# Decoder layer on eight cores: three more rooms for input weights, conv tiles not stored, MLP sends ahead of a copy, ten precast w_down tiles

**Trace summary.** How to read it: one execution, slowest core, us unless ns; L and a number is a source line. 1 busy time by engine, 2 the same in 40 slices (tenths; PEclk the granted TensorE clock), 3 DMA queues, 4 the chain that set the end, 5 groups by cost and what they waited for, 6 DMA issues and landing times.

```text
span 2926.5 us, 42349 instructions; the slowest of 8 cores (2906.1 to 2926.5 us)
## 1 busy us (share of the span) xinstructions
PE 2835.1 (97%) x13884; PEld 1334.0 (46%) x13884; DVE 1686.5 (58%) x2502; ACT 1074.2 (37%) x1887; POOL 134.7 (5%) x258
## 2 busy tenths in 40 slices
PE   6999999999999999999999999999999999899997
PEld 2454444444454444444444444444444444344446
DVE  6445455677775544565675544333346677866638
ACT  3233442333444522236665555555311113211133
POOL 0100000000000000000000000000000000000000
PEclk9999999999999999999999999999999999999999
DMA  7997557677957454748996686666888985985675
GB/s 176 204 184 134 99 107 181 130 161 204 268 127 123 83 102 87 155 85 170 202 215 142 131 187 130 130 130 130 159 154 158 173 161 124 259 191 100 131 159 173
DMA packets 189396, 447.62 MB, mean 153 GB/s; under 512 B 19968, under 2 KB 114432, under 8 KB 157568
## 3 DMA queue, kind: packets, MB, share of 16 engines
q0 software_dynamic: 35808, 268.45, 51.4%
q1 hardware_dynamic: 112624, 135.81, 16.2%
q10 hardware_dynamic: 40752, 40.65, 4.4%
HBM read 582.70 MB, written 93.85 MB: 231 GB/s over the span
## 4 chain that ended last, share of the span: by engine, by line
PE 86%; DMA 7%; DVE 3%; issue 2%; ACT 1%; SPq 0%; ACTq 0%; DVEq 0%; POOLq 0%; POOL 0%
PE pb L684 42%; PE pb L493 17%; PE pb L385 11%; PE pb L377 8%; PE pb L768 3%; PE pb L693 2%; DMA out<-rowH 2%; PE pb L397 1%; DMA tile<-w_in 1%; DMA rowH<-h_keep 1%; DMA hid_keep<-st 1%; PE pb L442 1%; DMA tile<-w_cv 1%; DMA wslot<-w_dn 1%; DMA f<-x 1%
## 5 line engine op out<-in xcount | busy, mean ns | idle before, releaser
L684 PE MATMUL pb<-rawH,wslot 128*128 128x512 f16 x1952 | 442.5, 379 | 11.1 <-ACT qp L1094 7.8
L1094 ACT ACTIVATE qp<-pb 128x512 f32<-128x512 f32 x342 | 203.0, 594 | 641.7 <-PE pb L684 637.2
L684 PE MATMUL pb<-rawU,wslot 128*128 128x512 f16 x1696 | 384.2, 379 | 0.0
L1223 DVE TENSOR_TENSOR qp<-qp,pb 128x512 f32<-128x512 f32 x192 | 131.9, 687 | 380.6 <-ACT qp L1094 238.7
L385 PE MATMUL pb<-u,tile 128*128 128x512 f16 x1344 | 297.3, 383 | 6.9 <-DMA tile<-w_in 6.9
L684 PEld LDWEIGHTS pb<-rawH,wslot 128*128 128x128 f16 x1952 | 190.3, 98 | 244.3 <-issue 18.5
L684 PEld LDWEIGHTS pb<-rawU,wslot 128*128 128x128 f16 x1696 | 166.0, 98 | 200.1 <-issue 0.2
L493 PE MATMUL pb<-u,tile 128*128 128x512 f16 x1024 | 234.7, 379 | 1.5 <-DVE tile L1437 1.4
L385 PEld LDWEIGHTS pb<-u,tile 128*128 128x128 f16 x1344 | 132.2, 99 | 167.7 <-issue 15.0
L1223 DVE TENSOR_TENSOR gq<-gq,pb 128x512 f32<-128x512 f32 x96 | 66.0, 688 | 242.5 <-ACT gq L953 121.6
L1223 DVE TENSOR_TENSOR f<-f,pb 128x512 f32<-128x512 f32 x185 | 126.8, 686 | 135.7 <-PE pb L684 91.9
(11 more groups left out here) (229 smaller groups left out, 3679.7 us busy)
## 6 DMA issues: line engine op xcount, KB each, us to landing
wslot<-w_up POOLq DMA_DIRECT2D x64, 1024.0 KB, 10.5
wslot<-w_dn POOLq DMA_DIRECT2D x56, 1024.0 KB, 11.0
tile<-w_in POOLq DMA_DIRECT2D x47, 1024.0 KB, 10.7
hid_keep<-st ACTq DMA_DIRECT2D x256, 128.0 KB, 7.4
tile<-w_o POOLq DMA_DIRECT2D x16, 1024.0 KB, 10.1
rawH<-hid_keep SPq DMA_DIRECT2D x16, 1024.0 KB, 25.6
rawU<-hid_keep SPq DMA_DIRECT2D x16, 1024.0 KB, 18.0
tile<-w_cv POOLq DMA_DIRECT2D x12, 1152.0 KB, 11.4
```

The lines of the kernel that those rows point to most:

```text
L684: inst = e.matmul(bk, lhsT=wslots[n % 3][:, blk, k, :], rhs=rhs[:, k, :], start=(start and k == 0), stop=(k == 7), skip_group_check=not start)
L1094: e.activation(out=qp[at % 6], in_=banks[3 * (n % 2) + src], func=AF.Copy).then_inc(act_done, T.up("act", "r%d" % (i + 1), n))
L1223: return e.tensor_tensor(out=out, in0=a, in1=b, op=ALU.add).then_inc(dve_done, T.up("dve", *step))
```

**Timings so far.**

| | before |
|---|---|
| median of 3 runs | 2936.26 us (2928.97 to 3172.01) |
| profiled execution | 2928.22 us |
| span of the slowest core (core 5) | 2926.5 us (cores 2906.1 to 2926.5) |
| PE busy | 2835.1 us, 97% |
| DVE busy | 1686.5 us, 58% |
| ACT busy | 1074.2 us, 37% |
| mean granted clock | 0.992 on core 5 |
| software DMA queue q0 | 268.45 MB, 51.4% of 16 engines |
| chain that ended last | PE 86%, DMA 7%, DVE 3%, issue 2% |

**Reference program.**

```python
u = rms_norm(h, g_pre_mix)
z_pool, v_conv, g_conv, gate_a, gate_b = split(u @ w_in)      # 1024, 1024, 1024, 2048, 2048 columns
y_a = causal_multiscale_pool(z_pool, w_grp, scale) @ w_pool_out
y_b = silu(layer_norm(causal_depthwise_conv31(v_conv * sigmoid(g_conv)))) @ w_conv_out
m = sigmoid(gate_a) * y_a + sigmoid(gate_b) * y_b
h = h + rms_norm(m @ w_o, g_post_mix)
u = rms_norm(h, g_pre_mlp)
f = square(relu(u @ w_up)) @ w_down                            # hidden width 8192
h = h + rms_norm(f, g_post_mlp)                                # meta tokens dropped
```

**Patch.** Tiles 4, 5, 6 and 11 of the first pass get room outside the four rooms: in the space of `F1`, of which the first half of raw x uses all until it is normalised, and in the upper half of `P0`. The other tiles of the front rotate through the four rooms. Three semaphores are added, and each tile's semaphore and wait counts come from tables. The loads of tiles 4 and 5 wait for `u`, that of tile 6 for a matmul group of z. A store to HBM is issued one tile later than before, only the nine v, g and z tiles are stored, and the second pass casts its conv tiles 0 to 3 from 32-bit. In the MLP the sends of hidden tiles 3 and 1 stand ahead of the copy for P6. Two more w_down tiles are cast ahead, for n = 104 and 105.

```diff
--- before.py
+++ after.py
@@ -88,10 +88,9 @@
     u2_d = nc.dram_tensor("u2_keep", [16, 128, TP], FP16, kind="Internal").ap()
     hid_d = nc.dram_tensor("hid_keep", [NPASS, 64, 128, TP], FP16, kind="Internal").ap()
 
-    w_dn16_d = nc.dram_tensor("w_dn16", [8, 128, 4096], FP16, kind="Internal").ap()
-
-    w16_d = [nc.dram_tensor(f"w16_{i}", [128, 4096 if i < 9 else 4608], FP16 if i < 9 else BF16, kind="Internal").ap()
-             for i in range(13)]
+    w_dn16_d = nc.dram_tensor("w_dn16", [10, 128, 4096], FP16, kind="Internal").ap()
+
+    w16_d = [nc.dram_tensor(f"w16_{i}", [128, 4096], FP16, kind="Internal").ap() for i in range(9)]
 
     cnt = [0]
 
@@ -233,13 +232,18 @@
 
         return kind in ("ga", "gb") or kind == "wo" and 0 < t < (8 if s == 0 else 7)
 
-    KEPT = [tile for tile in FRONT[0][3:] if tile[0] != "cv"] + [tile for tile in FRONT[0] if tile[0] == "cv"]
+    KEPT = [tile for tile in FRONT[0][3:] if tile[0] != "cv"]
+    EXTRA = {4: F1, 5: F1 + 20288, 6: P0 + 8192, 11: F1}
     tiles, tile_no = [], {}
     for s in range(NPASS):
         for n, (kind, t) in enumerate(FRONT[s] + MIX + WO):
             off = 9216 * (n % 4) if n < 16 else 12288 * ((n - 16) % 3)
             size = 9216 if kind == "cv" else 8192
             room_of = 12288 if quartered(kind, t, s) else size
+            if s == 0 and n in EXTRA:
+                off = EXTRA[n] - R0
+            elif s == 0 and 7 <= n < 16:
+                off = 9216 * ((n - 7) % 4 if n < 11 else (n - 12) % 4)
             over = max([i for i, old in enumerate(tiles) if old[0] < off + room_of and off < old[0] + old[2]], default=None)
             tile_no[kind, s, t] = len(tiles)
             bf = kind in ("cv", "po", "co") or s == 0 and (kind, t) in RAW
@@ -253,6 +257,20 @@
     last_over = [max(i for i, old in enumerate(tiles) if old[0] < 12288 * (n + 1) and 12288 * n < old[0] + old[2])
                  for n in range(3)]
 
+    tile_sem = [i % 4 for i in range(len(tiles))]
+    tile_sem[4:16] = [4, 5, 6, 0, 1, 2, 3, 4, 0, 1, 2, 3]
+    stored = [n for n in range(3, 16) if FRONT[0][n] in KEPT]
+
+    def next_over(n):
+        return min([i for i in range(n + 1, len(tiles)) if tiles[i][0] < tiles[n][0] + tiles[n][2]
+                    and tiles[n][0] < tiles[i][0] + tiles[i][2]], default=None)
+
+    def loads_to(i):
+        return 16 * sum(tile_sem[b] == tile_sem[i] for b in range(i + 1))
+
+    def stores_to(n):
+        return 16 * sum(tile_sem[b] == tile_sem[n] for b in stored if b <= n)
+
     def blocks(i):
         return tile_at[i].rearrange("p (b k c) -> p b k c", b=4, k=8)
 
@@ -269,8 +287,8 @@
 
     def quad_src(n):
         kind, s, q, t = quad(n)
-        if kind == "dn" and s == LAST and q == 0:
-            return w_dn16_d[t]
+        if 96 <= n < 106:
+            return w_dn16_d[n - 96]
         return (w_up_d if kind == "up" else w_dn_d)[8 * q + t]
 
     def quad_raw(n):
@@ -313,7 +331,7 @@
             return es.enter_context(nc.semaphore("s_" + name))
 
         mm_done, act_done, dve_done = semaphore("mm_done"), semaphore("act_done"), semaphore("dve_done")
-        tile_in = [semaphore(f"tile{i}") for i in range(4)]
+        tile_in = [semaphore(f"tile{i}") for i in range(7)]
         w_in = [semaphore(f"w_in{i}") for i in range(3)]
         v_in = [semaphore(f"v_in{i}") for i in range(8)]
         x0_in = [semaphore(f"x0_{i}") for i in range(8)]
@@ -328,8 +346,8 @@
         st_out = [semaphore(f"st_out{i}") for i in range(4)]
         u2_kept = [semaphore(f"u2_kept{i}") for i in range(2)]
         h_kept = [semaphore(f"h_kept{i}") for i in range(4)]
-        w16_kept = [semaphore(f"w16_kept{i}") for i in range(4)]
-        dn16_kept = semaphore("dn16_kept")
+        w16_kept = [semaphore(f"w16_kept{i}") for i in range(7)]
+        dn16_kept, dn16_more = semaphore("dn16_kept"), semaphore("dn16_more")
         f_kept = [semaphore(f"f_kept{i}") for i in range(7)]
         out_kept = semaphore("out_kept")
         cst_in, meta_in, wgrp_in = (semaphore(n) for n in ("cst_in", "meta_in", "wgrp_in"))
@@ -364,7 +382,7 @@
 
             def arrive(kind, s, t):
                 i = tile_no[kind, s, t]
-                e.wait_ge(tile_in[i % 4], 16 * (i // 4 + 1))
+                e.wait_ge(tile_in[tile_sem[i]], loads_to(i))
                 return tile_at[i]
 
             def leave(kind, s, t):
@@ -827,6 +845,8 @@
                         e.wait_ge(dve_done, T.at("dve", "zkeep", s, j - 4))
                     elif s == 0:
                         e.wait_ge(dve_done, T.at("dve", "u", 0, 0, 15))
+                        if j == 2 and h == 0:
+                            e.wait_ge(w16_kept[5], 16)
                     elif j == 0 and h == 0:
                         e.wait_ge(dve_done, T.at("dve", "u2", 0, 0, 15))
                         e.wait_ge(h_kept[0], 64)
@@ -1173,13 +1193,13 @@
                     finish(n - 1)
                 if n < 32 and 0 <= 2 * n - 6 < 32:
                     h_square(1, 2 * n - 6)
+                if 0 < n <= NUP:
+                    send(n - 1, 3)
+                    send(n - 1, 1)
                 if summed(n - 1):
                     f_square(n - 1, 0)
                     f_square(n - 1, 1)
                 copy_out(n, "P6", 1, 0)
-                if 0 < n <= NUP:
-                    send(n - 1, 3)
-                    send(n - 1, 1)
                 if summed(n - 1):
                     f_square(n - 1, 2)
                     f_square(n - 1, 3)
@@ -1341,6 +1361,8 @@
                         add(pt[s][i % 2][:, lo:1039], src[:, lo:1039], src[:, lo - sh:1039 - sh], "pt", s, j, i)
                         e.wait_ge(dve_done, T.at("dve", "pt", s, j, i))
                         src = pt[s][i % 2]
+                    if s == 0 and j == 4:
+                        e.wait_ge(w16_kept[6], 16)
                     e.scalar_tensor_tensor(out=pA[:, j, :].rearrange("q (p t) -> q p t", p=4),
                                            in0=src[:, 15:1039].rearrange("q (t p) -> q p t", p=4),
                                            scalar=1.0 / (2 << (j // 2)),
@@ -1963,19 +1985,25 @@
                     e.wait_ge(x0_in[7], 16)
                 if i == 3:
                     e.wait_ge(x1_in[2], 16)
+                if i == 4:
+                    e.wait_ge(dve_done, T.at("dve", "u", 0, 0, 3))
                 if i == 5:
+                    e.wait_ge(dve_done, T.at("dve", "u", 0, 0, 13))
+                if i == 6:
+                    e.wait_ge(mm_done, T.at("mm", "z", 0, 1, 0))
+                if i == 7:
                     e.dma_start(out=wgrp.rearrange("p a b c -> p (a b c)"), in_=w_grp_d).then_inc(wgrp_in, 16)
-                if 5 <= i < 18:
-                    n = i - 2
-                    e.wait_ge(tile_in[n % 4], 16 * (n // 4 + 1))
-                    e.dma_start(out=w16_d[KEPT.index(FRONT[0][n])], in_=tile_at[n]).then_inc(w16_kept[n % 4], 16)
-                for n in range(3, 16):
-                    if i == (n + 4 if n < 13 else n + 3):
-                        e.wait_ge(w16_kept[n % 4], 16 * ((n + 1) // 4 if n % 4 == 3 else n // 4))
+                for n in stored:
+                    if i == n + (3 if n < 12 else 2):
+                        e.wait_ge(tile_in[tile_sem[n]], loads_to(n))
+                        e.dma_start(out=w16_d[KEPT.index(FRONT[0][n])], in_=tile_at[n]).then_inc(w16_kept[tile_sem[n]], 16)
+                for n in stored:
+                    if i == next_over(n):
+                        e.wait_ge(w16_kept[tile_sem[n]], stores_to(n))
                 if over is not None:
-                    assert over >= i - 4
+                    assert all(b <= over for b in range(i) if tile_sem[b] == tile_sem[i])
                     e.wait_ge(mm_done, T.at("mm", "tile", over))
-                e.dma_start(out=tile_at[i], in_=src).then_inc(tile_in[i % 4], 16)
+                e.dma_start(out=tile_at[i], in_=src).then_inc(tile_in[tile_sem[i]], 16)
             for n in range(NQ):
                 if n < 3:
                     e.wait_ge(mm_done, T.at("mm", "tile", last_over[n]))
@@ -1983,10 +2011,13 @@
                     e.wait_ge(mm_done, T.at("mm", "W", n - 3))
                 if n == 96:
                     e.wait_ge(dn16_kept, 128)
+                if n == 104:
+                    e.wait_ge(dn16_more, 32)
                 e.dma_start(out=wslots[n % 3][:, 0:4, :, :].rearrange("p b k c -> p (b k c)"),
                             in_=quad_src(n)).then_inc(w_in[n % 3], 16)
-                if 66 <= n < 90 and n % 3 == 0:
-                    e.dma_start(out=w_dn16_d[(n - 66) // 3], in_=w_dn_d[(n - 66) // 3]).then_inc(dn16_kept, 16)
+                if 66 <= n < 96 and n % 3 == 0:
+                    e.dma_start(out=w_dn16_d[(n - 66) // 3], in_=w_dn_d[(n - 66) // 3]).then_inc(
+                        dn16_kept if n < 90 else dn16_more, 16)
             for t in range(8):
                 e.wait_ge(mm_done, T.at("mm", "W", 117 if t == 0 else 118 if t < 3 else 119))
```

**After the run.** New time over old: 0.9959, so close to no change.

The changed kernel takes 2924.3 us (median of 22 runs) against 2937.37 us before (22 runs). The ratio is 0.9959, 95% interval 0.9944 to 0.9973: 0.4% faster, 12 us. The medians are over all runs, of which some were disturbed; ratios and averages of core spans leave those out. The average of the eight core spans over the timed runs is 2915.5 us; that of before, timed beside the experiments, is 2925.4 us.

The account below looks back on a forecast made before the run. TensorE was taken to bound the kernel, busy 2835.1 of 2926.5 us, so only waits are recoverable. Terms 8 + 1 - 1 + 2 + 3 = 13 us took 2936 to about 2923; it predicted 2922 us, range 2905 to 2937.

Parts of the forecast that it names:

- The waits that it named: Whole kernel: all TensorE waits named add to under 30 us, 1% of the span, so 2% is out of reach.
- The front, 9 us forecast: First pass, 184 to 222 us: 8 of 9.6 us of tile waits recovered, and about 1 us for the clock.
- 2.7 us of conv tile waits: First pass front: two TensorE waits on conv tiles, counted in the 9.6 us of which 8 would be recovered.
- the clock, forecast at 1 us: First pass front, 184 to 222 us: granted clock is 0.92; about 1 us to be gained.
- Rooms and stores: First pass front: three more rooms start tiles 4 to 6 earlier; four conv stores no longer share DMA engines with loads.
- The second pass, 1 us lost: Second pass front: first four conv tiles read and cast from 32-bit again, adding 1 us.
- The feared loss of 5 to 10 us from late tiles: Slower case: second-pass 32-bit conv loads or the held Pool queue make tiles late, net 5 to 10 us, about 2943 us.
- The sends, 2 us: MLP before 1620 us: sending ahead of the P6 copy frees st earlier; 2 of 5.8 us of waits for ScalarE.
- The precast, 3 us: Second down projection: two more loads from 16-bit copies, where TensorE waits 11.6 us for VectorE; perhaps 3 us gained.

**Why the prediction was right, and where a step missed.**

**The main cause.** Nearly all of the 0.4% comes from one stall at the end of the first pass's weight front. Before, TensorE waited there for the last z tile (3.0 to 6.9 us, 4.5 us on the average core), because the Pool queue stood 6.4 to 9.4 us in front of a store of a conv tile that had not landed, with the z tile's load behind it. After, no core waits there. With the three more rooms and the dropped conv stores alone, the kernel took 0.9965 of the time before (interval 0.9935 to 0.9994), against 0.9959 for the whole change, and its cores were 9.2 us shorter on average, of 9.9 us. With the stores dropped and no more rooms they were 7.4 us shorter, with the rooms and no store dropped 5.8 us, each uncertain by 1.5 to 2 us. The marks in the traces show 6 to 9 us at the start of the MLP; what is above that is within the scatter.

**The total.** The prediction said that TensorE bounds the kernel and that only its waits can be recovered, under 30 us in all. The waits that it named add to 30.6 us, about 1% of the span, which changes nothing in the argument. It forecast 13 us and wrote 2922 us (2936 less 13 is 2923); measured were about 12 us and 2924.3 us. Its range up to 2937 us also held no gain at all, so that the time fell inside it is weak support. TensorE's busy time did not move (2834.3 and 2834.5 us on the average core).

**The front, 9 us forecast.** The first matmul after the front started at 240.5 us on the average core, and 242.7 us in a second profile, against 234.5 us after: 6 to 8 us. By the start of the MLP it was 1294.9 and 1297.6 against 1288.8 us, 6 to 9 us net of what the second pass cost. The forecast was sized on core 5, the slowest, where this mark moved by 9.1 us (243.3 to 234.2). The size is right for that core, and its parts are not quite. The forecast gave most of the 2.7 us of conv tile waits as recovered. They stayed: 3.5 us on core 5 after, and 1.6 us on the average core against 1.4 us before. What stood in for them was the clock, forecast at 1 us. On core 5 before, TensorE came out of its 6.9 us wait at the lower of its two clock levels (granted clock 0.50, which is 1.2 GHz):

```profile
220.70:226.30 5.60, 5.59 (x14) 1.96 (x15) 3.42 (x6) 2.77 (x8) 1.06 (x2) 0.50 1.06 166
```

It did 14 matmuls in those 5.60 us. From 191 us on, 64 matmuls of the same line had taken 13.98 us at a granted clock of 1.00, so 14 would have taken 3.1 us there: an estimate of 2.5 us lost to the clock. From 200 to 300 us the granted clock was 0.95 to 1.00 on the eight cores before, 0.97 on average, and 1.00 on all of them after. The Trainium skill, TensorE: Matmul & The Clock Gate, section "What's actually happening", says that the array's clock is gated to 1.2 GHz after TensorE has been idle. By that rule the loss goes with the wait, and the trace agrees: the clock fell on core 5 after TensorE had stopped, and in the changed kernel, without the wait, it fell on no core. On core 3 before, whose wait was only 3.1 us, it did not fall.

**Rooms and stores.** The forecast let both act: more rooms start loads earlier, fewer stores free the DMA engines. For TensorE each alone does it all: 235.0 us to the end of the front with only the stores dropped, 235.3 us with only the rooms added, 234.8 us with both. In the z tile's load the two do add. Its times on the mean of the eight cores, us:

| kernel | issued | issue to landing | landed |
|---|---|---|---|
| before | 197.9 | 20.9 | 218.8 |
| conv stores dropped alone | 193.3 | 21.0 | 214.3 |
| rooms alone | 189.8 | 19.9 | 209.7 |
| both, nothing else | 189.8 | 13.1 | 202.8 |

TensorE asks for the tile at about 214 us, so either edit meets that, dropping the stores alone with nothing to spare. Either alone gains by the earlier issue, and the transfer itself stays as long. It gets shorter only with both; what keeps it long when only the stores are dropped was not tested.

**The second pass, 1 us lost.** This came out as forecast: its mixer took 496.6 us in the three profiles with 16-bit conv tiles and four rooms, 497.0 us with 16-bit conv tiles and the more rooms, and 497.6 to 498.4 us in the four with 32-bit tiles. The feared loss of 5 to 10 us from late tiles did not come.

**The sends, 2 us: not shown.** The forecast had ScalarE's buffers `st` come free earlier. ScalarE's waits for `st` in the up passes were 9.4 us on the average core before (14.6 us in a second profile) and 2.9 us after. On core 5, before and after:

```profile
ACT st L1111 <- DMA hid_keep<-st: 17.0, 23, 1.7
```

```profile
ACT st L1131 <- DMA hid_keep<-st: 1.2, 3, 0.7
```

But the changed kernel with eight precast tiles has the same sends and shows 7.3 us, and 16.0 us on core 5, while the kernels whose sends were not moved show 7.2 us (stores dropped alone) to 18.5 us (rooms alone). So the fall is not shown to be the sends' doing. TensorE's waits for `qp` there were 2.2 and 3.4 us with the sends moved, and 2.6 to 6.2 us without. Adding the sends to the front took 1.5 us off the core average, no more than the scatter.

**The precast, 3 us: the step that failed.** The forecast took TensorE's 11.6 us of waits for VectorE in the second down projection as relieved by two loads from 16-bit copies. They were not. 11.6 us was the worst core of eight; the average was 5.4 us before, 7.0 us in a second profile, and 7.1 us with the precast alone. In the kernels with the front part they do not follow the precast either: 10.0 us after, 6.3 us with the extra precast taken back out of the change, but 12.2 us with the front alone, which has no extra precast. What the forecast left out is the price of making the copies. The w_down load right behind the tenth cast took 19.2 us to land on the average core, 17.7 us with the precast alone, and 8.1 to 8.8 us in every profile without that cast. In the changed kernel TensorE waited 3.1 to 4.1 us for a w_down tile just behind it, on four of eight cores; with the precast alone it waited at most 1.2 us. In the time, the precast is unresolved, and the two tests lean opposite ways: alone it took 0.9978 (0.9953 to 1.0003), its cores 3.6 us shorter with an uncertainty of 1.6 us, and taking it out of the change gave 0.9946 (0.9926 to 0.9967) against 0.9959 (0.9944 to 0.9973), the cores 0.8 us shorter.

So of the 13 us the 8 us of the front, net of the second pass, are borne out, and the 5 us of sends and precast are not. That the sum came so close is in part luck.

**What stays open.** In the profiles the stretch behind the first down projection is 204 to 213 us in the five kernels with a front part and 203 to 205 us in the three profiles without, which would give back a part of the gain. It starts at 2472 to 2476 us, still 2 to 10 us ahead of the others (2478 to 2483 us). TensorE's waits for VectorE go with it (6.3 to 12.2 us against 5.4 to 7.1 us on the average core), and so does the time at the lower clock level in that stretch (4.7 to 11.1 us against 2.6 to 3.8 us). The timed runs do not show a gain given back: their core averages are 6 to 11 us shorter for every kernel with a front part. A scatter of 197 to 211 us between the cores of one execution allows either reading, and it was not settled.

**What to carry to other kernels.**

A queue that issues loads in order is held by any wait in it, as here for 6.4 to 9.4 us by one store. Two cures were measured: drop the write-back whose source has not landed yet, or let the loads run further ahead, so that the source has landed when the store comes up. Moving the store behind the loads that do not need it would be a third, and was not tried. When two edits cure the same wait, time each alone before counting both; here either was enough. Size a wait by all cores and by marks inside the program, not by the slowest core of one profile, and charge a saved load with the transfer that prepares it. Before a fall in some wait is put down to an edit, look at the same wait in the kernels that lack the edit: here it was as low in some of them.

**What the runs showed of the hardware.**

A 1 MB weight load (16-bit size) issued right behind a cast of one w_down tile from HBM to HBM on the same queue took 19.2 and 17.7 us to land on the average core in the two kernels with that cast, and 8.1 to 8.8 us in the six profiles without it.

One core's stretch of second down projection, with the same matmuls, took from 197 to 219 us in these executions (core 0 of the changed kernel with eight precast tiles, core 2 with the front alone), where it has output stores, residual loads and weights in flight together. The two up passes together took 772.6 to 777.4 us on the mean of cores.

After TensorE had waited 6.9 us on core 5 before the change, its matmuls ran for 5.6 us at a granted clock of 0.50, 0.40 us each instead of 0.22 us.
